# Own rows and last norm weights in one transfer, with a new order of the first products and of the output products

**Trace summary.** How to read it: one execution, slowest core, us unless ns; L and a number is a source line. 1 busy time by engine, 2 the same in 40 slices (tenths; PEclk the granted TensorE clock), 3 DMA queues, 4 the chain that set the end, 5 groups by cost and what they waited for, 6 DMA issues and landing times.

```text
span 284.2 us, 3605 instructions; the slowest of 8 cores (280.2 to 284.2 us)
## 1 busy us (share of the span) xinstructions
PE 259.3 (91%) x1449; PEld 156.6 (55%) x1449; DVE 128.2 (45%) x229; ACT 86.7 (31%) x124; POOL 16.9 (6%) x40
## 2 busy tenths in 40 slices
PE   0479999999999999999999999999899999999871
PEld 0358756376558666568858887735463333333220
DVE  0796544133635977455867686093721000100002
ACT  1554443104584966554252422020110001000001
POOL 2000154000010104000000000000100000000000
PEclk9999999999999999999999999999999999999997
DMA  6999964999998766799999985689999999999971
GB/s 136 302 334 326 334 226 104 269 296 317 347 322 296 289 223 250 286 309 327 348 325 303 354 309 204 249 300 319 291 322 336 341 334 341 327 344 331 352 268 37
DMA packets 13751, 82.63 MB, mean 291 GB/s; under 512 B 1544, under 2 KB 2856, under 8 KB 4520
## 3 DMA queue, kind: packets, MB, share of 16 engines
q1 hardware_dynamic: 13656, 82.28, 87.6%
q10 hardware_dynamic: 80, 0.13, 0.1%
HBM read 81.75 MB, written 0.66 MB: 290 GB/s over the span
## 4 chain that ended last, share of the span: by engine, by line
PE 61%; issue 28%; DMA 3%; DVE 3%; ACT 2%; POOL 1%; SPq 0%; POOLq 0%; ACTq 0%
PE pj L1200 26%; PE pj L1188 13%; PE pj L1271 7%; DMA raw<-head 3%; PE pj L1216 2%; PE mx L1415 2%; PE mx L1424 1%; PE mx L1188 1%; PE mx L1344 1%; DVE xsT L825 1%; PE mx L1374 1%; PE mx L1356 1%; PE mx L1296 1%; PE mx L1406 1%; POOL stat L614 1%
## 5 line engine op out<-in xcount | busy, mean ns | idle before, releaser
L1200 PE MATMUL pj<-hH,w_hi 128*128 128x512 f32 x112 | 45.1, 403 | 0.0
L1200 PE MATMUL pj<-hH,w_lo 128*128 128x512 f32 x112 | 43.8, 391 | 0.0
L1200 PE MATMUL pj<-hL,w_hi 128*128 128x512 f32 x112 | 43.6, 390 | 0.0
L1188 PE MATMUL pj<-raw,hown 128*64 128x512 f32 x160 | 36.5, 598 | 0.0
L1188 PE MATMUL mx<-raw,fT 128*64 128x512 f32 x128 | 29.3, 598 | 2.6 <-DMA raw<-weights 2.6
L846 DVE TENSOR_TENSOR w_lo<-raw,w_hi 128x1024 fp32r<-128x1024 f32 x22 | 26.3, 1232 | 10.5 <-ACT w_hi L678 10.5
L1188 PE MATMUL pj<-raw,h2T 128*64 128x512 f32 x128 | 28.5, 595 | 0.6 <-issue 0.6
L825 DVE SCALAR_TENSOR_TENSOR xsT<-tok,cols,xsT 128x509 f32<-128x509 f32 (+2 forms) x30 | 22.5, 751 | 9.3 <-ACT xsT L664 8.5
L1200 PEld LDWEIGHTS pj<-hH,w_hi 128*128 128x128 f32 x112 | 21.0, 188 | 7.5 <-issue 3.6
L678 ACT ACTIVATE w_hi<-raw 128x1024 fp32r<-128x1024 f32 x22 | 22.1, 1049 | 5.2 <-DMA raw<-weights 3.4
L1200 PEld LDWEIGHTS pj<-hH,w_lo 128*128 128x128 f32 x112 | 21.0, 188 | 4.6
(11 more groups left out here) (252 smaller groups left out, 312.7 us busy)
## 6 DMA issues: line engine op xcount, KB each, us to landing
raw<-weights SPq DMA_DIRECT2D x72, 1024.0 KB, 15.5
xin<-head SPq DMA_DIRECT2D x4, 512.0 KB, 11.6
raw<-head SPq DMA_DIRECT2D x4, 512.0 KB, 10.5
raw<-weights SPq DMA_DIRECT2D x2, 512.0 KB, 31.4
rel_rows<-frow SPq DMA_DIRECT2D x1, 384.0 KB
tbias<-rel_rows SPq DMA_DIRECT2D x2, 128.0 KB, 8.3
x_own<-x_own SPq DMA_DIRECT2D x2, 128.0 KB, 8.8
wrow<-final_norm_w SPq DMA_DIRECT2D x2, 128.0 KB, 8.9
```

The costliest lines, as they stand in the source:

```text
L1188: m = pe.matmul(dst[OWN * h:OWN * h + OWN, first:first + cols.stop - cols.start], tokens(k), w, start=begins, stop=ends, skip_group_check= ...
L1200: m = pe.matmul(dst, w[:, kk, cols], h[:, kk, :], start=kk == 0 and x == 0, stop=kk == KT - 1 and x == 2)
```

**Old kernel.**

| | before |
|---|---|
| median of 3 runs | 285.45 us |
| the profiled execution's own time | 285.93 us |
| span in the profile (slowest core) | 284.2 us |
| PE busy | 259.3 us (91%) |
| DVE, ACT busy | 128.2 us (45%), 86.7 us (31%) |
| moved by DMA | 82.63 MB, mean 291 GB/s |
| share of the main queue in 16 engines' span | 87.6% |
| spans of the 8 cores | 280.2 to 284.2 us |

**Reference program.**

```python
h = rms_norm(x, norm_mix_w)
qa, ka, va, z, xbc, dt_raw, qs, ks_, vs, gate_logits = split_cols(h @ w_in)
oa = swa_sink_attention(qa, ka, va, sinks, rel_bias)
ob = ssd_mixer(z, xbc, dt_raw, conv_w, conv_b, dt_bias, a_log, d_skip, ssd_norm_w)
oc = stick_breaking_attention(qs, ks_, vs)
gates = sigmoid(gate_logits)                     # three gates of 1024
ua, ub, uc = oa @ wo[:512], ob @ wo[512:1536], oc @ wo[1536:]
merged = gates[0] * ua + gates[1] * ub + gates[2] * uc
x = x + merged @ w_merge
h = rms_norm(x, norm_ffn_w)
x = x + square(relu(h @ w_ff1)) @ w_ff2          # w_ff1 1024 x 4096, w_ff2 4096 x 1024
return rms_norm(x, final_norm_w)
```

**Modification.** The own rows and the norm weights are put side by side on the host as a (128, 1024) input and loaded by one transfer of 128 rows of 4 KB, where four transfers had moved 64 rows of 2 KB each; both tiles are now views of one. The steps of the first products, and those from `y_sum` 0 to the `ub` products, are put in another order. The first turn of the merged own rows is made inside the second half of the second merge product, before its last piece, and no longer behind it.

```diff
...
     k01_p, k01 = context("ks", C_KS, (0, 1))
     q_in = [(piece("w_in", 512 * j, 4, C_QS, 512, 4 * j), piece("w_in", 512 * j, 4, C_QA, 512, 4 * j)) for j in range(2)]
     qq = tile("qq", 0, [*q_in[0], *q_in[1]])
-    then(("x_make", 0), ("split", 0), ("x_square", 0), ("x_make", 1), ("v_half", (v[0], 0)), ("x_square", 1),
-         ("v_half", (v[1], 0)), ("split", 1), ("x_make", 2), ("v_half", (v[0], 1)), ("x_sum", 0), ("drain", v[0]),
-         ("x_square", 2), ("x_make", 3), ("v_half", (v[1], 1)), ("x_sum", 1), ("drain", v[1]), ("x_square", 3),
-         ("v_half", (v[2], 0)), ("v_half", (v[2], 1)), ("x_sum", 2), ("drain", v[2]), ("v_half", (v[3], 0)),
-         ("v_half", (v[3], 1)), ("x_sum", 3), ("split", k01_p), ("own", (qq, 0)), ("drain", v[3]), ("rows", 0),
-         ("bias_rows", 0))
+    then(("x_make", 0), ("split", 0), ("x_make", 1), ("split", 1), ("v_half", (v[0], 0)), ("x_square", 0),
+         ("v_half", (v[1], 0)), ("x_make", 2), ("v_half", (v[0], 1)), ("x_sum", 0), ("drain", v[0]), ("x_square", 1),
+         ("v_half", (v[1], 1)), ("v_half", (v[2], 0)), ("x_sum", 1), ("drain", v[1]), ("x_make", 3),
+         ("v_half", (v[2], 1)), ("x_square", 2), ("v_half", (v[3], 0)), ("x_sum", 2), ("drain", v[2]),
+         ("x_square", 3), ("v_half", (v[3], 1)), ("x_sum", 3), ("split", k01_p), ("own", (qq, 0)), ("drain", v[3]),
+         ("rows", 0), ("bias_rows", 0))
     k23_p, k23 = context("ks", C_KS + 256, (2, 3))
     z = pair("z", 0, "w_in", 0, C_Z)
     put(k01[0], ("dt", 0), first=[("split", k23_p)])
...
     put(xs[4], ("silu", 6), ("x_turn", 3), first=[("split", x_p[3])])
     put(xs[5], ("silu", 7), ("y_products", 1), ("x_turn", 4))
     then(("x_half", (xs[6], 0)), ("x_turn", 5), ("x_half", (xs[7], 0)), ("y_products", 2), ("x_half", (xs[6], 1)),
-         ("drain", xs[6]), ("conv", xs[6]), ("silu", 8), ("x_half", (xs[7], 1)), ("drain", xs[7]), ("y_sum", 0))
+         ("drain", xs[6]), ("conv", xs[6]), ("silu", 8), ("x_half", (xs[7], 1)), ("drain", xs[7]))
     own(uc, 0, ("x_turn", 6), ("conv", xs[7]), ("silu", 9))
-    own(uc, 1, ("y_turn", 0))
+    own(uc, 1, ("y_sum", 0))
+    own(ua, 0, ("x_turn", 7))
     drain(uc)
-    own(ua, 0)
+    own(ua, 1, ("y_turn", 0), ("y_products", 3), ("y_sum", 1))
     used = rows("w_out", W_ROW["ub"], 0, (0, 2, 1, 3))
     ub = [tile("ub", j, used) for j in range(2)]
-    own(ub[0], 0, ("x_turn", 7))
-    own(ub[1], 0, ("y_products", 3), ("y_sum", 1))
-    own(ua, 1, ("y_turn", 1), ("y_norm", 0))
+    own(ub[0], 0, ("y_turn", 1), ("y_norm", 0))
     drain(ua)
+    own(ub[1], 0)
     own(ub[0], 1)
     drain(ub[0])
     own(ub[1], 1, ("m_turn", 0))
...
         qbd = at("qbd", 146, [PAIRS, P])
         qabd = at("qabd", 148, [PAIRS, P])
         tok = at("tok", 106, [T])
-        wrow = at("wrow", 102, [512])
-        x_own = at("x_own", 100, [512])
+        own_rows = at("own_rows", 100, [1024])
+        x_own, wrow = own_rows[:, 0:512], own_rows[:, 512:1024]
         tbias = at("tbias", 152, [PAIRS, KEYS])
         pr = at("pr", 154, [PAIRS, KEYS])
         onehot = at("onehot", 150, [REL_PAD])
...
         half_in = [sem("half_in%d" % q) for q in range(2)]
         last_half_in = sem("last_half_in")
         cols_in, rel_in, dt_in = sem("cols_in"), sem("rel_in"), sem("dt_in")
-        rows_out, rows_in, x_own_in, final_w_in, done = (
-            sem("rows_out"), sem("rows_in"), sem("x_own_in"), sem("final_w_in"), sem("done"))
+        rows_out, rows_in, own_rows_in, done = (sem(n) for n in ("rows_out", "rows_in", "own_rows_in", "done"))
 
         weights_hi = sem("weights_hi")
         lo_vec = sem("lo_vec")
...
                 load_piece(n)
                 if n == FINAL_ROWS_AFTER:
                     sy.wait_ge(y_product, 4)
-                    for half in range(2):
-                        r, c = slice(64 * half, 64 * half + 64), slice(512 * half, 512 * half + 512)
-                        sy.dma_start(x_own[r, :], ins["x_own"][:, c]).then_inc(x_own_in, 16)
-                        sy.dma_start(wrow[r, :], ins["final_norm_w"][c].rearrange("(a n) -> a n", a=1)
-                                     .broadcast_to([OWN, 512])).then_inc(final_w_in, 16)
+                    sy.dma_start(own_rows[:, :], ins["own_rows"]).then_inc(own_rows_in, 16)
             sy.wait_ge(rows_ready[0], 1)
             sy.wait_ge(rows_ready[1], 1)
             sy.dma_start(out[:, 0:512], yout[0:OWN, :]).then_inc(done, 16)
...
                                                    op1=ALU.mult))
                         v.tensor_tensor(merged[:, cols], merged[:, cols], o, ALU.add).then_inc(merged_made, 1)
                     elif what == "merge":
-                        v.wait_ge(x_own_in, 32)
+                        v.wait_ge(own_rows_in, 16)
                         v.wait_ge(*tile_done(k))
                         o = x_own[:, 256 * i:256 * i + 256]
                         v.tensor_tensor(o, o, BANKS[b][:, 0:256], ALU.add).then_inc(bank_read[b], 1)
...
                     own(v.reciprocal(o, o))
                 elif kind == "final":
                     v.wait_ge(pe_done, len(MAIN))
-                    v.wait_ge(final_w_in, 32)
+                    v.wait_ge(own_rows_in, 16)
                     v.scalar_tensor_tensor(out=y[:, :], in0=BANKS[2], scalar=stat[:, 21:22], in1=x_own[:, :], op0=ALU.mult,
                                            op1=ALU.add).then_inc(x3_ready, 1)
                 elif kind == "result":
...
                 elif what == "ff2":
                     pe.wait_ge(f_copied, i + 1)
 
+            def x2_turn(k):
+                pe.wait_ge(*tile_read("merge", k))
+                pe.wait_ge(m_copied, k + 1)
+                for q in range(2):
+                    c0 = 256 * k + P * q
+                    m = pe.transpose(mx[:, 5 - k, P * q:P * q + P], x_own[:, c0:c0 + P], ident[:, :])
+                m.then_inc(x2_turned, 1)
+
             def pair_product(c, part):
 
 
...
                 stationary_ready(what, i, part)
                 mine = pieces_of(("own", (c, part)))
                 for x, n in enumerate(mine):
+                    if x and (c, part) == (tile_of("merge", 1), 1):
+                        x2_turn(0)
                     if n < len(PIECES) - 1:
                         loaded(n)
                     if what == "qq" and x == 0:
...
                         c0 = 256 * k + P * q
                         m = pe.transpose(mx[:, 5 - k, P * q:P * q + P], merged[:, c0:c0 + P], ident[:, :])
                     m.then_inc(m_turned, 1)
-                elif kind == "h2":
-                    pe.wait_ge(*tile_read("merge", k))
-                    pe.wait_ge(m_copied, k + 1)
-                    for q in range(2):
-                        c0 = 256 * k + P * q
-                        m = pe.transpose(mx[:, 5 - k, P * q:P * q + P], x_own[:, c0:c0 + P], ident[:, :])
-                    m.then_inc(x2_turned, 1)
+                elif kind == "h2" and k:
+                    x2_turn(k)
                 elif kind == "r2":
                     pe.wait_ge(x2_squares, 1)
                     pe.wait_ge(y_made, 1)
...
     return out
 
 
-INS = ["rel_bias", "final_norm_w"]
+def token_rows(rows, weights):
+
+    w = np.broadcast_to(weights, rows.shape)
+    return np.ascontiguousarray(np.concatenate([np.concatenate([rows[:, c], w[:, c]], axis=1)
+                                                for c in (slice(0, 512), slice(512, D))]))
+
+
+INS = ["rel_bias"]
 
 
 def kernel(**inputs):
...
         end = OWN * (core + 1)
         window = np.concatenate([np.zeros((T - end, D), x.dtype), x[0:end]])
         window = window.reshape(TT, P, KT, P).transpose(0, 3, 2, 1).reshape(TT, P, D)
-        per_core.append({**shared, "x_own": np.ascontiguousarray(x[end - OWN:end]),
+        per_core.append({**shared, "own_rows": token_rows(x[end - OWN:end], inputs["final_norm_w"]),
                          "head": first_rows(columns(inputs, token_flags(core)), window, shared["weights"])})
     args = {n: nc.dram_tensor(n, a.shape, mybir.dt.from_np(a.dtype), kind="ExternalInput").ap()
             for n, a in per_core[0].items()}
```

**After the run.** The kernel now needs 1.2% less time.

The kernel takes 282.02 us (median of 4 runs, 281.44 to 282.25) where it took 285.46 us (284.64 to 285.75): a ratio of 0.9878, 95% interval 0.9855 to 0.9901. That is 3.4 us faster. The profiled execution took 281.96 us; its span is 280.2 us on the slowest core and 277.8 to 280.2 us over the eight. Some executions of most of these kernels took over 300 us with the cores of one or both dies at a lower clock; the medians of the experiments count them, the ratios and their intervals leave them out.

What follows compares the result with a forecast made beforehand. The prediction took the kernel as bound by its transfers where the change moves bytes: 285.45 less 0.8 us for the single transfer, with 0.2 for shorter issue and the rest 0, about 284.5 us, between 283.4 and 285.6.

Steps and rivals of the forecast that it cites:

- The limit: Whole kernel: transfers bind it where bytes move; engines full from 204 us to past 240, matmuls wait 2.6 us for last weights.
- The new order of the output products: Output products: removes short PE waits under 1 us, but the queue has work waiting either way; counted as 0.
- The single transfer: Own rows and norm weights, slow stretch 204 to 208 us: 128 rows of 4 KB for 256 of 2 KB save 0.8 us.
- the next stretch: Stretch behind 204 to 208 us, at 363 GB/s: about 0.6 of the 1.3 us may be only when bytes were counted.
- The other 0.2 us: Issue of the own rows' transfers: allowance of 0.2 us for the shorter issue.
- PE's shorter path: PE at the output products: fewer short waits would only make PE wait longer at the end; counted as 0.
- The earlier turn of the merged rows: Turn of the merged own rows, made earlier: PE would only wait longer at the end; counted as 0.
- The start: First products: second tile's product about 1.3 us sooner, fourth tile's sum of squares at 38.3 for 38.13 us; 0 ± 0.4 us.
- The way to the other side: Start: late squares hold up drains, PE idles 1 us more before row scales, kernel ends at 286.4 us; chance of slower 0.10.

**Why the prediction was wrong.**

The forecast was 284.5 us, between 283.4 and 285.6; the kernel took 282.02 us. The direction and the kind of limit were right, the size was not, and what was missing was a cause, not a rounding.

**The limit.** "Bound by its transfers where the change moves bytes" was right. Before, the feed-forward stage took 61.6 us on a typical core, where PE alone needs 58.9, and all eight cores waited for weights at the end. With only the orders of the products changed, PE reached that stage 1.3 us sooner and the kernel took 285.24 us beside 285.83: nothing that can be measured arrived.

**The new order of the output products, counted as 0: the step that failed.** The prediction gave the order 0 because "either way the queue has work waiting", and took the 8.8 us that the own rows' transfers needed to land as the sign of it. It looked at the order only as a path of PE and did not ask what else is worked out from the place of a step. But between 160 and 188 us, ahead of those rows, the queue had been waiting for free buffers. The first sum of y stands two main products later, and the plan lends the place of the y tile to a weight piece until that step. This lent one more buffer of 1 MB, so that the queue moved a piece more there (8.2 MB in place of 7.3 on the mean of the eight cores). This is the main cause: with the limit of that buffer put back, and everything else of the change kept, the kernel took 284.85 us, ratio 0.9972, where the whole change gives 0.9878. It is worth 2.7 us of the 3.4. With the four old transfers in both, two kernels that differ in that limit alone took 285.24 and 283.7 us: 2.0 us by their ratios.

**The single transfer, counted as 0.8 us.** The stretch was rightly picked: there the transfer engines were full and moved 230 GB/s in place of 336, and 128 rows of 4 KB for 256 of 2 KB took that away. That the length of the rows was the reason is not shown, as the old form also read one row 64 times. Alone it gave 284.1 us, ratio 0.9948 (0.9923 to 0.9973), which is 1.5 us, but from 0.8 to 2.2 us by the interval; with the new orders in place it gave 0.6 us without the lent buffer and 1.3 us with it, by the ratios. The packets themselves took 0.7 us less of the 16 engines. So 0.8 us is at the low end, and that it was too small is not shown. It did not follow from its own terms, though: 1.3 less the 0.6 taken off for the next stretch, which moved 363 GB/s, is 0.7 us, and a cost of the new rows would lower that. The other 0.2 us, for a shorter issue of the transfers, no run shows by itself. The Trainium skill, in Perfetto Trace Analysis under DMA Optimizations, says that batching transfers of 2 KB into 4 or 8 KB can raise the throughput much; the trace agrees, with 251 GB/s for the old form and 328 for the new in the same 4 us of one core, with the same doubt about the row that was read 64 times. The Trainium skill, in DMA: Bandwidth & Descriptors under Specifications, puts the least size for line rate at 512 B; the trace does not go against it, as 46% of the 2 KB packets took 88 ns or less and most of the 4 KB ones 159 ns. The mean over all 2 KB packets was 142 ns, and what slowed the others stays open.

**PE's shorter path, counted as 0.** Right as long as the weights end the kernel, wrong once the buffer was lent. With the lent buffer and the single transfer but nearly the old order, the kernel took 284.62 us with no core waiting for weights: PE's own path from the first output product to the feed-forward products was then 30.7 us, where the old order makes it 29.4 and the changed one 28.1. Of these 2.6 us half is a wait for VectorE that the mixed order adds itself, and the slowest core of the profiled execution lost 1.6 us more while its granted clock was 0.50 (1.2 GHz); so this run shows that PE then ends the kernel, and not what the changed order is worth by itself. The earlier turn of the merged rows, also counted as 0, is about 0.6 of the 1.3 us by which the path became shorter. The gains do not add up: each side's saving counts only up to where the other begins to end the kernel.

**The start, counted as 0 plus or minus 0.4 us.** Right in its size. The second token tile's product was forecast 1.3 us sooner and came 2.5 us sooner on the slowest core, 1.9 us if counted from the first matmul; the last sum of squares, forecast 0.2 us later, came 0.4 us later from the first matmul on the median core. From the first matmul to the key products that core took 33.3 us in place of 32.9; on the slowest one PE waits 1.3 us for the last squares. With the old start put back the kernel took 281.74 us.

**The way to the other side**, squares so late that the row scales slip by 1 us and the kernel ends at 286.4 us, did not happen: the key products, which hang on these scales, came 0.4 us later on the median core.

**What to carry to other kernels.**

When a plan works out buffers from the place of steps, a step that moves also moves the time from which, or until which, memory may be lent: write out which piece goes where before and after, and look at the stretches where the queue waits for a buffer, for a megabyte gained there comes back at the end if the transfers end the kernel. And when the queue and TensorE are within a few microseconds of each other, work out both sides' ends apart; the saving is that of the later one, up to the other.

**What the runs showed that I had not expected.**

In five of the 32 core traces with the old order of the start, and in none of the 32 with the new one, the granted clock fell to 0.50 (1.2 GHz) for 3.4 us soon after TensorE had idled before the second token tile, and these cores came to the key products about 1 us later. With the old start put back the kernel was no slower, so in the whole it cost nothing that could be measured. And between the key products and the first `uc` matmul all cores of all eight kernels took the same time to within 0.07 us (141.86 to 141.93), so that in this stretch not one of the changes to the transfers or to the start touched PE.
